# A second block of 64 rows for the fullest expert inside the expert loop, x2 kept in DRAM, and a reordered stretch ahead of the loop

**Profiler page.** One profiled execution on the slowest core, in us unless ns is written; L12 is line 12 of the kernel. 1 busy time (PEld: TensorE's weight loads), 2 busy tenths in 40 slices (PEclk: granted clock), 3 DMA queues, 4 the chain that ended last, 5 costly groups with the idle time before them and its releaser, 6 DMA issues.

```text
span 1813.9 us, 20833 instructions
## 1 busy us (share of the span) xinstructions
PE 1621.8 (89%) x7154; PEld 1137.5 (63%) x7154; DVE 1194.0 (66%) x1173; ACT 740.2 (41%) x676; POOL 260.5 (14%) x328
## 2 busy tenths in 40 slices
PE   2999999999999659999999999999999999999670
PEld 2788888887778446665565565666556566655450
DVE  5788888888778786564565555557555555655355
ACT  3322222223462344463454455356354534634331
POOL 0000000000002230211231221122122112111000
PEclk8899999999999869999999999999999999999795
DMA  7233333333457838999999999999999999999715
GB/s 290 84 93 107 101 93 93 93 93 116 140 174 268 293 105 349 412 405 421 406 406 405 419 404 406 423 406 403 411 411 404 400 421 401 403 409 393 316 48 232
DMA packets 170733, 528.50 MB, mean 291 GB/s; under 512 B 13709, under 2 KB 105869, under 8 KB 117963
## 3 DMA queue, kind: packets, MB, share of 16 engines
q1 hardware_dynamic: 158636, 494.52, 70.0%
q0 software_dynamic: 12064, 33.57, 5.1%
HBM read 520.17 MB, written 17.30 MB: 296 GB/s over the span
## 4 chain that ended last, share of the span: by engine, by line
PE 66%; DMA 13%; DVE 9%; issue 8%; ACT 3%; SPq 0%; POOL 0%; POOLq 0%; ACTq 0%; DVEq 0%
PE ps L1653 29%; PE ps L1664 9%; PE ps L1502 8%; PE ps L1503 8%; PE ps L1504 8%; DMA craw<-in_w_down_dram 7%; ACT csplit L666 2%; DMA craw<-in_w_gu_dram 2%; DMA ada_ring<-in_ada_w_dram 1%; DVE ae L1190 1%; DVE csplit L1089 1%; PE ps L1679 1%; DVE acc L831 1%; DMA prow<-in_cf_conv_dram 1%; PE ps L1689 1%
## 5 line engine op out<-in xcount | busy, mean ns | idle before, releaser
L1089 DVE TENSOR_TENSOR csplit<-craw,csplit 128x2048 fp32r<-128x2048 f32 x204 | 464.2, 2291 | 318.2 <-ACT csplit L666 318.1
L666 ACT ACTIVATE csplit<-craw 128x2048 fp32r<-128x2048 f32 x204 | 389.8, 1913 | 323.8 <-DMA craw<-in_w_down_dram 148.6
L1653 PE MATMUL ps<-csplit,xe 128*128 128x512 f32 x1632 | 377.0, 392 | 0.8 <-DVE csplit L1089 0.8
L1653 PEld LDWEIGHTS ps<-csplit,xe 128*128 128x128 f32 x1632 | 309.2, 190 | 66.7 <-DVE csplit L1089 1.5
L1653 PE MATMUL ps<-csplit,ae 128*128 128x512 f32 x816 | 217.3, 423 | 41.0 <-DVE ae L1190 41.0
L1502 PE MATMUL ps<-hT,split 128*128 128x512 f32 x576 | 227.4, 395 | 2.5 <-DVE hT L846 2.5
L1664 PE MATMUL ps<-craw,xs 128*64 128x512 f32 x1024 | 226.8, 595 | 0.0
L1503 PE MATMUL ps<-hT,split 128*128 128x512 f32 x576 | 225.2, 391 | 0.0
L1504 PE MATMUL ps<-hT,split 128*128 128x512 f32 x576 | 225.1, 391 | 0.0
L1653 PEld LDWEIGHTS ps<-csplit,ae 128*128 128x128 f32 x816 | 163.4, 205 | 82.8 <-issue 47.8
L866 DVE SCALAR_TENSOR_TENSOR cv<-v,pcol,cv 128x512 f32<-128x512 f32 x240 | 180.3, 751 | 7.3
(11 more groups left out here) (295 smaller groups left out, 1626.7 us busy)
## 6 DMA issues: line engine op xcount, KB each, us to landing
craw<-in_w_gu_dram SPq DMA_DIRECT2D x264, 1024.0 KB, 14.2
craw<-in_w_down_dram SPq DMA_DIRECT2D x132, 1024.0 KB, 10.5
raw<-in_w_in_dram SPq DMA_DIRECT2D x72, 512.0 KB, 4.0
ada_ring<-in_ada_w_dram POOLq DMA_DIRECT2D x32, 512.0 KB, 5.6
ada<-in_ada_w_dram SPq DMA_DIRECT2D x8, 1024.0 KB, 23.1
yt<-y_rows SPq DMA_DIRECT2D x8, 1024.0 KB, 11.9
raw<-in_sc_out_dram SPq DMA_DIRECT2D x8, 512.0 KB, 4.8
raw<-in_cf_out_dram SPq DMA_DIRECT2D x8, 512.0 KB, 3.7
```

The source lines that it names most:

```text
L666: act.activation(csplit[q][:, 0, :], craw[slot][:, :], ACT.Copy).then_inc(c_hi, 1)
L1089: dve.tensor_tensor(csplit[q][:, 1, :], craw[slot][:, :], csplit[q][:, 0, :].bitcast(F32), ALU.subtract).then_inc(c_lo, 1)
L1653: last = pe.matmul(ps[:, b, :], stand[:, a, k, :], csplit[q][:, w, col:col + HALF], start=False, stop=(end and a == 1))
```

**Old kernel.**

| what | value |
|---|---|
| median of three runs | 1816.11 us |
| profiled execution: its time, its span | 1815.69 us, 1813.9 us |
| PE busy | 1621.8 us (89%) |
| DVE busy | 1194.0 us (66%) |
| ACT busy | 740.2 us (41%) |
| POOL busy | 260.5 us (14%) |
| DMA | 528.50 MB, mean 291 GB/s |
| chain that ended last | PE 66%, DMA 13%, DVE 9%, issue 8%, ACT 3% |

**Task.**

```python
h = rms_norm(x, mix_pre_g) * (1 + scale1) + shift1
x = x + gate1 * rms_norm(mixer(h), mix_post_g)          # x2 in the kernel
h = rms_norm(x, moe_pre_g) * (1 + scale2) + shift2      # h2 in the kernel
logits = h @ w_router + b_router
top_val, top_idx = top_k(logits, 4); gate = softmax(top_val)
# per expert e, on the tokens that chose it:
hg = xblk @ w_gu[e] + b_gu[e]
gt = minimum(hg[:, :1024], 7.0); up = clip(hg[:, 1024:], -7.0, 7.0)
yb = ((up + 1) * gt * sigmoid(1.702 * gt)) @ w_down[e] + b_down[e]
# y[token] = sum of gate * yb over its 4 experts
x = x + gate2 * rms_norm(y, moe_post_g)
```

**Modification.** The fullest expert (apart from expert 0) now stands at the big place of pair 8 (TWIN). Its rows 128 to 191 are a third block of that pair, the "twin", of 64 rows; it reads the raw fp32 weights in the slots between their use by the big block and their next load. Buffers for it take the place of x2, which is stored to DRAM after h2 and read back behind the last pair's loads. `over_block` stays for what is left, behind a test for `n_over > 0` on each engine. In the stretch ahead of the loop the first splits of weights are made earlier, the places of the experts come from a table (`of_rank`), the order of the experts is handed to SP before the token tables are made, and row 3 of the modulation gets its bias by a matmul instead of on POOL.

```diff
 (SP)
-            def pair_loads(j, nxt):
+            def pair_loads(j, nxt, twin=False):
...
-                    sp.wait_ge(c_lo, j * UNITS + (i + 1))
+                    if twin:
+                        sp.wait_ge(c_mm, j * UNITS + (i + 1 + SPL))
+                    else:
+                        sp.wait_ge(c_lo, j * UNITS + (i + 1))
...
+            for t in range(TT):
+                sp.dma_start(x2_rows[t * P:(t + 1) * P, :], x2[:, t, :]).then_inc(x2_stored, 16)
             sp.wait_ge(mod2_done, 2)
             for i in range(6, 8):
                 first_unit(i)
             sp.wait_ge(route_step, 3)
-            with sp.Fori(0, PAIRS - 1) as j:
+            with sp.Fori(0, TWIN) as j:
+                pair_loads(j, j + 1)
+            pair_loads(TWIN, TWIN + 1, twin=True)
+            with sp.Fori(TWIN + 1, PAIRS - 1) as j:
                 pair_loads(j, j + 1)
             pair_loads(PAIRS - 1, None)
...
+            sp.wait_ge(yt_put, 16)
+            sp.dma_start(x2[:], x2_rows.rearrange("(t p) n -> p t n", p=P)).then_inc(x2_full, 16)
             sp.wait_ge(moe_done, 1)
 (ACT, ahead of the loop)
-            square_x(2, 6)
-            root(3, 2, 7)
-            square_x(3, 7)
-            root(3, 3, 8)
-            act.wait_ge(row_mm, 8)
-            act.activation(rows[:, 3, :], both(2), ACT.Copy).then_inc(b2_done, 1)
...
+            square_x(2, 6)
+            act.wait_ge(row_mm, 8)
+            act.activation(rows[:, 3, :], both(2), ACT.Copy).then_inc(b2_done, 1)
+            big_high(0, 0)
+            big_high(0, 1)
+            root(3, 2, 7)
+            square_x(3, 7)
             copy_h2T(0)
             copy_h2T(1)
+            root(3, 3, 8)
...
-            act.wait_ge(mod2_done, 2)
-            big_high(0, 0)
+            act.wait_ge(h2_done, TT)
             act.wait_ge(bst_full, 192)
             act.activation(bias[:, :], bst[:, :], ACT.Copy).then_inc(bias_hi, 1)
-            big_high(0, 1)
+            big_high(0, 2)
 (DVE, ahead of the loop; 12 small steps from rank_col on become 6)
+            big_low(0, 0)
             dve.wait_ge(rank_mm, 1)
...
+            dve.wait_ge(b2_done, 2)
+            dve.tensor_tensor(rows[:, 3, :], rows[:, 3, :], gbc[:, 2, :], ALU.mult).then_inc(mod2_done, 1)
             dve.wait_ge(place_mm, 1)
+            dve.tensor_scalar(order[0:1, :], ps[0:1, 6, 0:EXPERTS], -1.0, None, ALU.add).then_inc(route_step, 1)
+            dve.wait_ge(place_mm, 2)
...
-                if a == 3:
-                    dve.wait_ge(place_mm, 2)
-                    dve.tensor_scalar(order[0:1, :], ps[0:1, 6, 0:EXPERTS], -1.0, None, ALU.add).then_inc(route_step, 1)
...
             dve.tensor_copy(gate_of[:, :], ps[:, 0, P:2 * P]).then_inc(tokens_ready, 1)
+            big_low(0, 1)
 (DVE, in the twin's pair; ACT has a copy or a sigmoid for each)
                 ae_low(j)
+                if twin:
+                    twin_swiglu(j)
                 big_low(j, KC + 2)
                 big_low(j, KC + 3)
+                if twin:
+                    dve.wait_ge(twin_tr, 2)
 (PE)
+            def twin_gu_unit(j, i):
+                small_unit(i, j * 48 + 16, [xt[:, i % 4, i // 4, :]], (6, 7), i == KC - 1, done=c_mm)
+
+            def twin_down_unit(j, i):
+                small_unit(i, j * 48 + 48, [at_[:, i % 2 * 2 + r, i // 2, :] for r in range(2)], (0,), i == 3, done=c_mm)
...
+                if twin:
+                    pe.wait_ge(xs_done, j + 1)
+                    turn_twin()
                 pe.wait_ge(xe_lo, j + 1)
                 gu_bias(j)
                 for i in range(KC):
-                    gu_unit(n, i)
+                    gu_unit(n, i, not twin)
+                    if twin:
+                        if i == 0:
+                            pe.wait_ge(yg_done, j + 1)
+                            pe.wait_ge(twin_hot, 2)
+                            small_bias(6, 0, hot_t)
+                            small_bias(7, 1, hot_t)
+                            pe.wait_ge(twin_copy, 1)
+                        twin_gu_unit(j, i)
...
-                turn_acts(j, j * 2)
+                turn_acts(j, j * 2 + shift)
                 for i in range(5, KC):
                     small_gu_unit(j, i)
+                if twin:
+                    turn_half_acts(j * 2 + 1, 2, twin_tr)
...
+                for i in range(4):
+                    down_unit(n, i, not twin)
+                    if twin:
+                        pe.wait_ge(twin_copy, 2)
+                        twin_down_unit(j, i)
+                    if i == 1:
+                        turn_half_acts(j * 2 + 1 + (1 if twin else shift), 5, as_tr)
+                    if i == 2 and nxt is not None:
+                        turn_tokens(nxt)
...
+                if twin:
+                    pe.wait_ge(twin_copy, 3)
...
-            with pe.Fori(0, MAX_OVER) as j:
-                with pe.If(j < n_over):
-                    over_block(j)
+            with pe.If(n_over > 0):
+                with pe.Fori(0, MAX_OVER) as j:
+                    with pe.If(j < n_over):
+                        over_block(j)
```

More of the change, by code:

```diff
@@ L202, in build @@
         rank_col = at("rank_col", o, [P, 1]); o += 32
-        late = at("late", o, [P, 1]); o += 32
-        pos4 = at("pos4", o, [P, 1]); o += 32
-        spread = at("spread", o, [P, 1]); o += 32
+        where = at("where", o, [P, 3]); o += 32
+        top_row = at("top_row", o, [P, EXPERTS]); o += 128
+        of_rank = at("of_rank", o, [P, 3, EXPERTS]); o += 384
         st2 = at("st2", o, [P, 6, TT]); o += 96
@@ L452, in _ @@
             n_over = sp.value_load(n_over_i[0:1, 0:1], min_val=0, max_val=MAX_OVER)
[L453 to L456, removed]
+            with sp.If(n_over > 0):
+                with sp.Fori(0, MAX_OVER) as j:
+                    with sp.If(j < n_over):
+                        code_j = sp.value_load(code_row[0:1, ds(j, 1)], min_val=0, max_val=P - 1)
+                        over_loads(j, sp.value_load(order[0:1, ds(code_j // 4, 1)], min_val=0, max_val=EXPERTS - 1))
+            sp.wait_ge(yt_put, 16)
+            sp.dma_start(x2[:], x2_rows.rearrange("(t p) n -> p t n", p=P)).then_inc(x2_full, 16)
             sp.wait_ge(moe_done, 1)
@@ L474, in _ @@
                 act.wait_ge(ss_done, t + 1)
[L475 to L480, removed]
+            act.wait_ge(norm_step, 1)
+            act.activation(rr[:, :], rs[:, :], ACT.Sqrt).then_inc(norm_step, 1)
+            act.wait_ge(cond_step, 1)
+            act.activation(pcol[:, :, :], ps[:, 0, 0:KC * N_ROWS].rearrange("p (k r) -> p k r", k=KC), ACT.Copy).then_inc(cond_step, 1)
+            act.wait_ge(cond_step, 2)
+            act.activation(csig[:, :], pcol[:, :, R_C], ACT.Sigmoid).then_inc(cond_step, 1)
             for k in range(KC):
@@ L732, in ys_copy, with twin_copies, ytw_copy, pair @@
                 act.activation(ys[:, :], ps[:, 4, :], ACT.Copy, scale=gate_s_now[:, 0:1]).then_inc(ys_done, 1)
-            def pair(j, nxt):
+            def twin_copies(n, dst, src):
+                act.wait_ge(twin_tr, n)
+                act.activation(dst[:, :, :, :].rearrange("p k h n -> p (k h n)"), src, ACT.Copy).then_inc(twin_copy, 1)
+            def ytw_copy(j):
+                act.wait_ge(c_mm, j * UNITS + UNITS + SPL)
+                act.activation(ytw[:, :], ps[:, 0, :], ACT.Copy, scale=gate_s[:, PAIRS:PAIRS + 1]).then_inc(twin_copy, 1)
+            def pair(j, nxt, shift, twin=False):
+                if twin:
+                    twin_copies(1, xt, ps[:, 5, :])
                 for i in range(4, KC):
                     big_high(j, i)
-                sigmoid_gate(j * 2, D)
+                sigmoid_gate(j * 2 + shift, D)
                 big_high(j, KC)
@@ L775, in _ @@
             xs_copy(0)
-            with act.Fori(0, PAIRS - 1) as j:
-                pair(j, j + 1)
-            pair(PAIRS - 1, None)
+            with act.Fori(0, TWIN) as j:
+                pair(j, j + 1, 0)
+            pair(TWIN, TWIN + 1, 0, twin=True)
+            with act.Fori(TWIN + 1, PAIRS - 1) as j:
+                pair(j, j + 1, 1)
+            pair(PAIRS - 1, None, 1)
             act.wait_ge(codes_ready, 2)
             n_over = act.value_load(n_over_i[0:1, 0:1], min_val=0, max_val=MAX_OVER)
-            with act.Fori(0, MAX_OVER) as j:
-                with act.If(j < n_over):
-                    over_block(j)
+            with act.If(n_over > 0):
+                with act.Fori(0, MAX_OVER) as j:
+                    with act.If(j < n_over):
+                        over_block(j)
             for t in range(TT):
@@ L798, in _ @@
             dve.wait_ge(ss_done, TT)
[L799 to L802, removed]
+            dve.tensor_scalar(rs[:, :], ss[:, :], 1.0 / D, NORM_EPS, ALU.mult, ALU.add).then_inc(norm_step, 1)
+            dve.wait_ge(norm_step, 2)
+            dve.reciprocal(rs[:, :], rr[:, :]).then_inc(norm_step, 1)
+            dve.wait_ge(norm_step, 3)
             for t in range(TT):
```

(145 more changed lines are left out.)

124 lines of the change are left out of this document (68 added, 56 removed).

**Forecast.** In the loop DMA (share 1.00) and PE (61.5 of 64.2 us per pair) were both taken as close limits, so added PE work shows nearly in full. 1816.1 - 70 + 24 - 4 = 1766 us, 8 in 10 between 1756 and 1778.

**After the run.** New time over old: 0.9733, so faster.

The changed kernel took 1768.74 us (median of 4 runs, 1765.88 to 1769.15), the kernel before, in 4 runs, 1817.32 us (1814.22 to 1820.65): a ratio of 0.9733, 95% interval 0.9721 to 0.9745. That is 48.6 us less.

What follows compares the result with a forecast made beforehand.

Steps and rivals of the forecast that it cites:

- the loads of the experts' rows start about 70 us earlier: Behind the last pair: without extra block and empty rounds these loads, issued at 1776.63, start about 70 us earlier.
- The last scatter had been given 7.0 us to land: Behind the last pair: the small scatter issued at 1699.68 lands after 7.0 us, at about 1706.7.
- 64 more rows suffice for the fullest expert: Extra block's stretch: 0.33 MB of software-queue traffic means at most about 40 rows, so 64 more are enough.
- The third block costs 21.7 us of matmuls in pair 8 and 4 us of transposes, biases and a wait: Pair 8: 96 small matmul instructions add 21.7 us on PE; transposes, biases and an activation-chain wait add an estimated 4 us.
- The matmuls were priced from 16 in 3.61 us: Pair 8: small matmul instructions take 3.61 us for 16, so 96 of them take 21.7 us.
- A little of the DMA's lead comes back in pair 9: Pair 9, after the added work: a little DMA lead is regained, leaving a net plus 24 us.
- The reordered stretch and the earlier first loads give 4 us: Ahead of the loop: expert order known earlier and two early splits let first loads start while DMA idles; minus 4 us.
- each load of 1 MB ahead is worth 2.5 us: First loads of the loop: each 1 MB load made ahead saves 2.5 us at 411 GB/s.
- What stood against those 4 us: Stretch ahead of the loop: two splits put among the small routing steps count against the gain, without their own size.

**Why the prediction was right, and which steps missed.**

The forecast was 1766 us (1756 to 1778); 1768.74 us was measured. The main cause is the one named: the extra block of the fullest expert behind the last pair is gone. With that block alone taken out of the kernel before (one small DMA fills its three rows of y_rows), the kernel took 1747.45 us in place of 1819.37, 71.9 us less, more than the change as a whole gains. The block had three rows to do, and for them loaded 12 MB again, ran 144 full matmuls and put its own gather, scatter and activation chain in series behind the loop. The steps, one by one:

- Without the extra block and the empty rounds the loads of the experts' rows start about 70 us earlier: right in mechanism, too small in size. The last scatter had been given 7.0 us to land, read in a stretch where the extra block's weight loads shared the DMA engines. Without those it lands in 2.3 us, and the rows' loads start 74.5 us earlier against that scatter (76.95 us behind it before, 2.45 after). The kernel before without the block and the rounds took 1743.00 us, 76.4 us less; the empty rounds alone are 4.45 us of this (1747.45 to 1743.00 us).
- 64 more rows suffice for the fullest expert, because the software queue moved only 0.33 MB in the extra block's stretch: right. There were three rows.
- The third block costs 21.7 us of matmuls in pair 8 and 4 us of transposes, biases and a wait: right in mechanism. Without its work on PE, ACT and DVE and its later release of the slots, the changed kernel took 1741.20 us, so it costs 27.5 us in all, and the trace has 24.5 of them in pair 8 (89.0 against 64.5 us) and 2.2 in pair 7. Nearly all of pair 8's share is PE busy time (24.4 us). The matmuls were priced from 16 in 3.61 us; they take 22.4 (12 units of 1.87). The alternation of the two kinds of units adds about 0.25 us to each of the eight big ones that stand right behind a small one, some 2 us. The wait of 3.00 us for its activations is no extra, as PE is idle for 3.02 us in that pair without the third block too. And the pair got some 1.6 us back from the clock (granted 1.00 in place of 0.97), which the forecast didn't have. The 2.2 us of pair 7 were not in the forecast; 0.6 of them are transposes, the rest stays open.
- A little of the DMA's lead comes back in pair 9, a term of some 2 us, as 21.7 and 4 were put down as net 24: wrong. Pair 9 took 64.7 us after pair 8's 89.0 us, and 64.8 us in the kernel without the third block. The DMA engines were busy only 0.76 of pair 8, and that time is simply lost. The likely reason is that the eight slots limit how far loads can run ahead; no run tried more slots.
- The reordered stretch and the earlier first loads give 4 us: mis-sized. Without extra block, rounds and third block the whole rest of the change is worth 1.8 us (1743.00 against 1741.20 us, with runs that overlap, so not told apart from nothing). Counted from the mixer's last matmul, the profiles have the token table 3.3 us earlier and pair 8 about 2.4 us earlier. The step that failed is "each load of 1 MB ahead is worth 2.5 us". Only the first loads of the loop were ahead, the first by 18 us (issued at 650.38 against 668.53) and the second by 10 us (665.87 against 675.79); the eighth was issued at 692.6 against 692.9. Each waits in the code for DVE's low split of the unit that holds its slot, so the pace of the splits used up the lead. The last two loads of expert 0's own units went 16 us later instead (648.30 against 632.53). And in pair 0 the DMA share is 0.86 to 0.90, with PE busy 59.8 of 61.2 us, so the pair is not bound by DMA.
- What stood against those 4 us was named but not priced: a split of 2.3 us on DVE right behind the token tables. It made POOL's copy of one column, which picks the first block's tokens, take 2.18 us in place of 0.20. With that split moved behind the small copies, the first block's tokens reach PE 5.7 us after the table and not 8.6, though the time of the whole kernel (1766.27 us) can't be told apart from 1768.74.

So the forecast is close in part by luck, as the errors cancel. By medians the terms are -76.4 (forecast -70), +27.5 (+24) and -1.8 (-4), together -50.7 us from 1819.37; the change was measured as -48.6 us from 1817.32, and the forecast was -50.

**What to carry to other kernels.**

A block that catches the overflow of a data-dependent size costs its full series of loads, matmuls and drain, even for three rows: look up how many rows it really has (the bytes of its gather and scatter tell) and do them beside weights that are on the chip anyway. Where a loop is limited by DMA and PE about equally, work added to PE in one round is paid in full (24.4 us of it made the round 24.5 us longer), and here the ring of eight buffers didn't carry the idle DMA time over to the next round (64.7 us against 64.8). When two profiles are compared, count from a point ahead of the changed code: here the end of the mixer alone moved by up to 4 us from one profile to the next, which hid what the reordering gained. Price an early load only by the stretch in which it is used, and an instruction put "for free" into a stretch of short dependent steps also by what its neighbour engine then waits.

**What the runs showed of the hardware.**

- A tensor_tensor of DVE with two SBUF inputs (128x2048, 2.28 us, 663.42 to 665.70) stretched a POOL copy of 128x1 that began 0.15 us behind it to 2.18 us, to 665.75; alone it takes 0.20 us. The Trainium skill, page "SBUF — State Buffer", section "SBUF: two separate sides", says that DVE and GpSimd share a port pair that one of them holds exclusively for a whole instruction, while the other is blocked, and counts a DVE instruction with two SBUF inputs among those that take it against a GpSimd one that reads SBUF. The trace agrees: the copy ended 0.05 us behind the split.
- Rounds of a loop that only tests a register and skips took some 0.45 us each on POOL; 16 of them at the end of the kernel cost 4.45 us of the measured time.
- The indirect scatter of the last small block landed in 2.3 us with the weight loads out of the way (in the changed kernel and in the kernel before without its extra block), and in 7.0 us beside them.
- Alternating shapes cost PE time: 12 matmuls of 128x128 by 512 took 2.99 us behind eight with a 128x64 weight, 2.74 us among their like, and those eight 1.87 us, where their share of 16 in 3.61 us would be 1.81.
- The granted clock makes the same work cost a different time: the first 24 matmuls of the big down projection in pair 8 took 7.36 us at a granted clock of 0.77 (in the changed kernel without its third block), and 5.71 us at 1.00 (in the changed kernel).
